# Spare fp32 matmuls around the router's top-2 choice in a two-layer encoder

**Trace summary.** One profiled execution on the slowest core, in us unless ns is written; L12 is line 12 of the kernel. 1 busy time (PEld: TensorE's weight loads), 2 busy tenths in 40 slices (PEclk: granted clock), 3 DMA queues, 4 the chain that ended last, 5 costly groups with the idle time before them and its releaser, 6 DMA issues.

```text
span 1455.5 us, 19724 instructions
## 1 busy us (share of the span) xinstructions
PE 1404.9 (97%) x6619; PEld 1168.0 (80%) x6619; DVE 1159.2 (80%) x1359; ACT 998.9 (69%) x1270; POOL 1.6 (0%) x13
## 2 busy tenths in 40 slices
PE   6989999999989999999999999999999999999995
PEld 5768788888678888888788888878888888888884
DVE  4885555457676997997999798799989979989995
ACT  4485444354756877887788688778878877878783
POOL 0000000000000000000000000000000000000000
PEclk9999999999988999999999999999999999999998
DMA  7506455373167998998899799889979989998960
GB/s 280 181 9 224 173 175 198 118 249 137 52 231 282 396 370 315 367 378 329 313 398 383 290 379 379 315 329 397 387 284 389 372 311 380 386 362 299 390 234 31
DMA packets 155077, 417.50 MB, mean 287 GB/s; under 512 B 4976, under 2 KB 10896, under 8 KB 147088
## 3 DMA queue, kind: packets, MB, share of 16 engines
q1 hardware_dynamic: 155024, 416.90, 76.6%
HBM read 415.84 MB, written 1.05 MB: 286 GB/s over the span
## 4 chain that ended last, share of the span: by engine, by line
PE 90%; DVE 5%; issue 2%; ACT 2%; DMA 1%; SPq 1%; DVEq 0%; ACTq 0%
PE psum L1284 27%; PE psum L1286 27%; PE psum L1285 27%; PE psum L1556 2%; PE psum L1486 2%; DVE w_lo L851 1%; DMA raw<-in_w_in 1%; PE psum L1448 1%; PE psum L1472 1%; ACT arena L645 0%; DVE x L1206 0%; DVE neg_max L980 0%; PE psum L1369 0%; PE psum L1607 0%; PE psum L1397 0%
## 5 line engine op out<-in xcount | busy, mean ns | idle before, releaser
L851 DVE TENSOR_TENSOR w_lo<-raw,w_hi 128x1024 fp32r<-128x1024 f32 (+2 forms) x454 | 527.6, 1207 | 114.0 <-ACT w_hi L558 110.8
L558 ACT ACTIVATE w_hi<-raw 128x1024 fp32r<-128x1024 f32 (+2 forms) x454 | 462.4, 1048 | 137.2 <-PE psum L1286 126.3
L851 DVE TENSOR_TENSOR w_lo<-arena,w_hi 128x1024 fp32r<-128x1024 f32 x336 | 392.5, 1220 | 28.3 <-ACT w_hi L558 25.4
L558 ACT ACTIVATE w_hi<-arena 128x1024 fp32r<-128x1024 f32 x336 | 345.8, 1059 | 46.1 <-PE psum L1286 43.4
L1284 PE MATMUL psum<-w_hi,g_hi 128*128 128x512 f32 x928 | 367.5, 396 | 3.6 <-DVE w_lo L851 2.6
L1286 PE MATMUL psum<-w_hi,g_lo 128*128 128x512 f32 x928 | 362.0, 390 | 0.0
L1285 PE MATMUL psum<-w_lo,g_hi 128*128 128x512 f32 x928 | 361.4, 389 | 0.0
L1284 PE MATMUL psum<-w_hi,y_hi 128*128 128x512 f32 x568 | 222.0, 391 | 2.5 <-DVE y_lo L1051 2.5
L1286 PE MATMUL psum<-w_hi,y_lo 128*128 128x512 f32 x568 | 221.6, 390 | 0.0
L1285 PE MATMUL psum<-w_lo,y_hi 128*128 128x512 f32 x568 | 221.0, 389 | 0.0
L1284 PEld LDWEIGHTS psum<-w_hi,g_hi 128*128 128x128 f32 x928 | 175.3, 189 | 39.0 <-DVE w_lo L851 3.4
(11 more groups left out here) (192 smaller groups left out, 913.1 us busy)
## 6 DMA issues: line engine op xcount, KB each, us to landing
raw<-in_moe_w_gate SPq DMA_DIRECT2D x28, 2048.0 KB, 9.9
raw<-in_moe_w_up SPq DMA_DIRECT2D x28, 2048.0 KB, 9.9
arena<-in_moe_w_up SPq DMA_DIRECT2D x28, 2048.0 KB, 9.7
arena<-in_moe_w_down SPq DMA_DIRECT2D x28, 2048.0 KB, 9.5
arena<-in_moe_w_gate SPq DMA_DIRECT2D x28, 2048.0 KB, 9.2
raw<-in_moe_w_down SPq DMA_DIRECT2D x28, 2048.0 KB, 9.1
raw<-in_w_in SPq DMA_DIRECT2D x6, 2048.0 KB, 14.6
raw<-in_ffn_w_gate SPq DMA_DIRECT2D x5, 2048.0 KB, 7.9
```

The lines of the kernel that those rows point to most:

```text
L558: sc.activation(dst, src, ACT.Copy).then_inc(hi_ready, 1)
L851: ve.tensor_tensor(lo, src, hi, ALU.subtract).then_inc(lo_ready, 1)
```

**Starting point.**

| | us or share |
|---|---|
| time, median of 3 (lowest, highest) | 1457.19 (1457.02, 1459.71) |
| the profiled execution's own time | 1457.23 |
| its span in the trace | 1455.5 |
| PE busy | 1404.9 (97%) |
| DVE busy | 1159.2 (80%) |
| ACT busy | 998.9 (69%) |
| PE's share of the chain of work that ended last | 90% |
| mean granted clock of TensorE | 0.987 |

**Task.**

```python
def moe_swiglu(h, router, w_gate, w_up, w_down):
    b, s, d = h.shape
    t = h.reshape(b * s, d)
    logits = (t @ router).astype(jnp.float32)
    top_v, top_i = lax.top_k(logits, TOP_K)          # TOP_K = 2, 8 experts
    gates = jax.nn.softmax(top_v, axis=-1)
    combine = jnp.sum(jax.nn.one_hot(top_i, N_EXPERTS, dtype=jnp.float32)
                      * gates[..., None], axis=1)
    y = jnp.zeros((b * s, d), jnp.float32)
    for e in range(N_EXPERTS):
        ye = swiglu(t, w_gate[e], w_up[e], w_down[e]).astype(jnp.float32)
        y = y + combine[:, e:e + 1] * ye
    return y.reshape(b, s, d).astype(h.dtype)
```

**Patch.** Eighteen fp32 matmuls of the identity with the constant triangle `before`, 128x128 each, go to bank 7 after the router's last matmul and ahead of the wait for the mask; five more follow the five ranking matmuls. Nothing reads what they write.

```diff
--- before.py
+++ after.py
@@ -1533,6 +1533,13 @@
                     ins = pe.matmul(logits[:, t, 0:EXPERTS], hT_lo[:, k, tk], r_halves[:, k, 0, :],
                                     start=False, stop=(k == KC - 1), skip_group_check=True)
             ins.then_inc(routed_ps, 1)
+
+            def keep_running(n):
+
+                for _ in range(n):
+                    pe.matmul(bank[7][:, 0:P], ident[:, :], before[:, :], start=True, stop=True)
+
+            keep_running(18)
             pe.wait_ge(mask_ready, 1)
             E = EXPERTS
             m = [mask[:, t, 0:E] for t in range(TOKS)]
@@ -1541,6 +1548,7 @@
             pe.matmul(bank[6][:, E:2 * E], before[:, :], m[1], start=False, stop=True)
             pe.matmul(bank[6][:, 2 * E:3 * E], ones[:, :], m[0], start=True, stop=False)
             pe.matmul(bank[6][:, 2 * E:3 * E], ones[:, :], m[1], start=False, stop=True).then_inc(ranked_ps, 1)
+            keep_running(5)
 
             def experts(unit0, tile0, fb0, tok0, e0):
                 def gather(e):
```

**Predicted.** TensorE was taken to bound the experts; 3.4 us from the gather and 1.1 from the first products, with 0.1 lost, made 4.4 us less, and with 0.2 allowed for the load queue 1453.0 us. Range 1451.0 to 1456.5 us.

**After the run.** About level: a run takes 0.35% less time than it did.

| | before | after |
|---|---|---|
| median of 12 runs, us | 1457.11 | 1451.39 |
| lowest to highest, us | 1455.66 to 1459.71 | 1450.52 to 1455.46 |
| profiled execution, its span | 1455.5 | 1449.5 |
| mean granted clock | 0.987 | 0.994 |

The ratio of the times is 0.9965, with a 95% interval of 0.9957 to 0.9974: 3.8 to 6.3 us less. The medians stand 5.7 us apart.

What follows compares the result with a forecast made beforehand.

Steps and rivals of the forecast that it cites:

- wide spare matmuls in PE's idle time bring the clock back: Before the ranking: 18 matmuls fill PE's 4.60 us idle time and raise the clock after 3.5 to 5 us.
- the return of the clock at 436: During the 18 spare matmuls: nine or ten run slow, the clock rises at about 436, the rest run fast.
- the end of the 18 at 1.2 us after the mask: Ahead of the ranking: the spare matmuls end near 437.8, 1.2 us after the mask.
- a late ranking costs next to nothing: Ranking ends near 439.0, VectorE splits until 438.85 anyway; the gather starts at 440.0 at the latest, 0.1 us lost.
- shrink the gain to 3 us: Case where the clock rises late around the router: the gain shrinks to about 3 us.
- the gather 3.4 us: The gather's 32 matmuls, 439.89 to 446.77 at 1.2 GHz before, save 3.4 us at 2.4 GHz.
- the first expert products 1.1 us: First products after the gather, slow from 446.77 to about 449.1 before, save 1.1 us.
- the five behind the ranking fit in the wait for the pick: Between ranking and gather: the five other spare matmuls fit in the wait for the pick.
- The strongest way to be slower: Spare matmuls leave the clock down: 18 last 7.7 us, ranking delayed 3.1 us, end 1460.3 us; chance of slower 0.08.
- the load queue: Weight loads, some tiles ahead, shouldn't take the gain back; 0.2 us allowed for it.
- a forecast of 4.2: Whole kernel: the terms sum to 4.4 us less, with 0.2 us allowed for the load queue, giving 1453.0 us.

**Why the prediction was right, and where it was off.**

The kernel became faster, 1451.39 us where 1453.0 was forecast, within 1451.0 to 1456.5. The main cause of the measured outcome is TensorE's clock. In the kernel before, it fell to 0.50 (1.2 GHz) during the router's 8- and 16-column matmuls, or just behind them in a second trace, and stayed there for about 20 us. With the change it was back at 1.00 before the gather, which took 3.63 us instead of 6.88. The control with the same 23 spare matmuls cut to 8 columns kept PE just as busy, the clock stayed at 0.50, and the kernel took 1460.49 us against 1457.18 before. Both kernels were traced twice; a pair below is one trace of each.

- The prediction said that wide spare matmuls in PE's idle time bring the clock back 3.5 to 5 us after they begin. Right, nearly to the figure: two traces of the change show 3.7 and 4.9 us, and two traces of kernels with the same 18 but the five left out or narrow show 3.7 and 3.3. The Trainium skill's page "TensorE: Matmul & The Clock Gate", Part 1, says that the default state is throttled and that activity releases the throttle. The traces agree in part: the clock rose under 128-column fp32 matmuls, but 7.70 us of unbroken 8-column ones and, in the kernel before, 6.88 us of the gather left it at 0.50.
- It put the return of the clock at 436, and the end of the 18 at 1.2 us after the mask. The traces show the return at 432.1 and 434.3, and the end 0.38 us before the mask in one and 1.1 us after it in the other. The step counted from the trace of before, where half of the router's matmuls ran slow and the idle time began 5.35 us after the first of them; in the traces of the change the clock fell further on in the router's matmuls or behind them, and the spare ones began 3.67 and 4.61 us after the first.
- It said that a late ranking costs next to nothing, because VectorE is busy with splitting anyway. Right: in the trace where the ranking began 1.1 us late, the gather began 13.22 us after the first router matmul, against 13.27 before. The late return of the clock didn't shrink the gain to 3 us either, as was feared: counted from the first router matmul, the first expert product came 3.30 us earlier in that pair and 3.41 in the other.
- It gave the gather 3.4 us. Measured: 3.25 in both pairs of traces.
- It gave the first expert products 1.1 us. From the first to the 13th the change won 1.09 us in one pair of traces and 2.08 in the other, as the clock of the kernel before returned at about 449.1 in one and 450.3 in the other. The size of this term changes from run to run.
- It said that the five behind the ranking fit in the wait for the pick, and gave them no other part. They fit: 0.68 us of the wait was left over in one trace, and in the other the gather started without idle time behind them. That they had no other part is where the step missed. With the five left out, the clock returned as well, but fell again 1.1 us into the gather, and the kernel took 1456.44 us: the gain was gone, at a ratio of 0.9997 (0.9987 to 1.0007). With the five kept but 8 columns wide the wait was filled as well, and the kernel took 1455.96 us, with the gather slow again in its trace. With the five alone it took 1456.43 us. So the gain came only with both parts, the 18 that brought the clock back and the 128-column five behind which it stayed. That the forecast holds although it saw no such part for the five is luck: they happened to be in the change.
- The strongest way to be slower was that the spare matmuls leave the clock down: 7.7 us for the 18 and 1460.3 us in all. That didn't happen with 128 columns, but it is what the control with 8 columns did: 7.68 us and 1460.49 us.
- It said that the load queue, being some tiles ahead, shouldn't take the gain back, and allowed 0.2 us. Nearly right: of what was won by the 13th product, 0.46 us was lost again before the last turn of the activations (L1486, near the end) in one pair and 0.28 in the other. TensorE's waits for the low weight halves rose from 2.6 to 3.0 us and from 2.7 to 3.1.

The sum: between the first router matmul and the last turn the change gave 3.41 + 0.63 = 4.04 us in the first pair of traces and 3.30 + 1.80 = 5.10 in the second, 4.6 on the mean, against a forecast of 4.2. The timed runs say 3.8 to 6.3, and their medians 5.7: some 1 us of that isn't accounted for. The traces of before also reached the router 1.93 and 0.84 us later. The eight traces of this study, all with the same code up to that point, reached it anywhere from 424.41 to 426.62 us. In the first pair the clock was below 1.00 in other stretches of the two executions (0.83 over 30 to 40 us and 0.91 over 140 to 160 before, 0.83 over 370 to 380 after). The four traces with 23 spare matmuls, wide or narrow, reached it at 424.41 to 424.84 us and the four with fewer or none at 425.68 to 426.62; whether that is more than chance, eight executions don't show.

Open: five of the change's first twelve runs took 1452.8 to 1455.5 us while the other seven took 1450.5 to 1451.5. None of the five was traced. Three of them had a lower mean granted clock, 0.988 to 0.989 against 0.992 to 0.994 in the seven, as a clock that returned later or fell again would give; the other two had 0.993, so that wouldn't explain them all. Other numbers than 18 and five weren't tried.

**What to carry to other kernels.**

Where a run of narrow matmuls and waits sits between wide stages, read the granted clock over it and behind it: the cost may lie in the stage that follows, here a gather at half speed for 6.88 us. Wide fp32 spare matmuls in an idle stretch gave that back here. What waited behind them had slack on another engine, and the later, shorter wait up to the gather had to hold wide work too. Before crediting it to the clock, run the same spare matmuls narrow.

**What the runs showed of the hardware that wasn't expected.**

- PE was busy without a gap and the clock stayed low: at 0.50 through 7.70 us of 8-column fp32 matmuls and through 6.88 us of a gather in 128-column fp32r ones. It rose 3.3, 3.7, 3.7 and 4.9 us after the first of the 128-column fp32 ones, in four traces.
- It also fell while PE was busy: 2.0, 2.6 and 3.0 us into the router's 8- and 16-column matmuls in three traces.
- The fall can come behind the wait or the narrow matmuls: with the 18 alone the clock was still 1.00 in the idle 1.90 us before the gather, and fell 1.1 us after PE had begun to work again. In the first trace of the change it fell 0.3 us after the first wide spare matmul.
- At 1.2 GHz an fp32 matmul of 8 columns cost 0.43 us (7.68 us for 18), and one of 128 columns 0.43 us too (2.14 us for five): cutting the width saved nothing there.
